# Eight-core encoder layer: block norms from sums over four tokens a partition, and a new order of VectorE's evacuations and taps

## What was changed

In iterations 0 to 18 the norms (input norms of blocks 3 to 15, latent norms of blocks 1 to 19) are computed in another form. The squares are now the stationary operand, four times with every fourth token, and a column of 1/dim is the moving one; one column of PSUM then holds the means of 128 tokens. VectorE adds epsilon to the 4 or 8 columns, GpSimd raises them to the power -0.5, SyncE stores them to DRAM as rows of 512, and loads the rows back to all 128 partitions. ScalarE's Ln and Exp remain for the other norms. In the same change, TensorE's first two gate pairs of a window stand ahead of the first two projections of a block, ScalarE's squares of the latents stand ahead of the gates' Exp, and VectorE evacuates a block's projections and multiplies the latent norms in between the taps of the convolution.

```diff
     ab_d = nc.dram_tensor("ab", [3 * NB + 2 * (-(-(CH + 1) // 512)), 2, 128, 4, 512], F32, kind="Internal").ap()
+    rows_d = nc.dram_tensor("rows", [5 * NB, 2, 512], F32, kind="Internal").ap()
     hf_d = nc.dram_tensor("hf", [4, 128, CH + 1], F32, kind="Internal").ap()
...
         LP = f32(192)
+        NRT = [LP[:, 104 + 8 * i:112 + 8 * i] for i in range(2)]
+        SHARE = LP[:, 120:122].bitcast(BF16)
         lam_o, flg_o, ba_o, bi_o = (PPL[n][0] for n in ("lam", "flg", "ba", "bi"))
...
         id_w, q_root, q_in, o_nrm, tr_mm = (sig(n) for n in ("id_w", "q_root", "q_in", "o_nrm", "tr_mm"))
+        row_e, row_r, row_st, row_in = bq_w, q_root, q_in, wy_in
         wkt_in, ident, h_mm, hs_ex, hd_w = (sig(n) for n in ("wkt_in", "ident", "h_mm", "hs_ex", "hd_w"))
...
+        def by_rows(i):
+
+            return [u for u in norms(i) if i >= 0 and u[1] < KB - 1]
+
+        def by_act(i):
+            return [u for u in norms(i) if u not in by_rows(i)]
+
         A_ITERS = range(-5, NL + 1)
-        nrm_no = {}
+        nrm_key = []
         for i in A_ITERS:
-            for u in norms(i):
-                nrm_no[u] = len(nrm_no)
-        nrm_key = {v: k for k, v in nrm_no.items()}
+            if by_rows(i):
+                nrm_key.append(("rows", i))
+            nrm_key += by_act(i)
+        nrm_no = {u: b for b, u in enumerate(nrm_key)}
+        by_row_of = {u: i for i in A_ITERS for u in by_rows(i)}
+
+        def row_cols(i):
+            whats = [u[0] for u in by_rows(i)]
+            return slice(0 if "ss" in whats else 4, 4 if whats == ["ss"] else 8)
+
+        def norm_in(e, *u):
+            if u in by_row_of:
+                i = by_row_of[u]
+                e.wait_ge(row_in.s, row_in.at(i, by_rows(i)[0][0]))
+            else:
+                e.wait_ge(nrm_rb.s, nrm_rb.at(*u))
+
+        def norm_bank_free(e, u):
+            b = nrm_no[u] - 2
+            if b >= 0:
+                last = nrm_key[b]
+                if last[0] == "rows":
+                    e.wait_ge(row_e.s, row_e.at(last[1]))
+                else:
+                    e.wait_ge(nrm_ln.s, nrm_ln.at(*last))
         a_tiles = []
...
                     sp.dma_start(out=STGY3, in_=w_in[:, 512:1280].rearrange("(k p) c -> p k c", p=128)).then_inc(wy_in.s, wy_in.tick16("w"))
+            def rows_store(w):
+                c = row_cols(w)
+                sp.wait_ge(row_r.s, row_r.at(w))
+                sp.dma_start(out=rows_d[w, c.start // 4:c.stop // 4, :].rearrange("g (p j) -> p g j", p=128),
+                             in_=NRT[w % 2][:, c].rearrange("p (g j) -> p g j", j=4)).then_inc(row_st.s, row_st.tick16(w))
+
+            def rows_load(w):
+                for what, k in by_rows(w)[::-1]:
+                    sp.wait_ge(row_st.s, row_st.at(w))
+                    if what == "ss":
+                        sp.wait_ge(pj_out.s, pj_out.at(k - 2, 5))
+                        out = rstd_of(k)
+                    else:
+                        sp.wait_ge(*((ckvn.s, ckvn.at(k - 1)) if k <= K1 else (cqn.s, cqn.at(k - 1, 1))))
+                        out = KRB
+                    sp.dma_start(out=out, in_=rows_d[w, 0 if what == "ss" else 1, :].partition_broadcast(128)).then_inc(
+                        row_in.s, row_in.tick16(w, what))
+
             for w in range(NL):
...
                 sp.dma_start(out=ab_d[w, 0, :, :, 0:n], in_=ta(w)[:, :, 0:n]).then_inc(a_st.s, a_st.tick16(w))
+                if by_rows(w):
+                    rows_store(w)
+                    rows_load(w)
                 sp.wait_ge(g_b.s, g_b.at(w))
...
             pool.memset(ONESB, 1.0)
+            for c, d in enumerate((D, 128, 256)):
+                pool.memset(SHARE[:, c:c + 1], 1.0 / d)
             pool.memset(ONESF, 1.0).then_inc(consts.s, consts.tick("all"))
...
                     x_block(i + 4)
+                if by_rows(i):
+                    c = row_cols(i)
+                    pool.wait_ge(row_e.s, row_e.at(i))
+                    pool.tensor_tensor(out=NRT[i % 2][:, c], in0=NRT[i % 2][:, c], in1=NEGH[:, 0:1].to_broadcast([128, c.stop - c.start]),
+                                       op=ALU.pow).then_inc(row_r.s, row_r.tick(i))
+                    pool.wait_ge(row_r.s, row_r.at(i))
                 if i == -4:
...
                     proj(i + 2, range(2, 6))
-                for u in norms(i):
-                    what, k = u
-                    b = nrm_no[u]
-                    if b >= 2:
-                        pe.wait_ge(nrm_ln.s, nrm_ln.at(*nrm_key[b - 2]))
-                    bank = ps[2 + b % 2]
+                if by_rows(i):
+                    norm_bank_free(pe, ("rows", i))
+                    bank = ps[2 + nrm_no["rows", i] % 2]
+                    for what, k in by_rows(i):
+                        if what == "ss":
+                            pe.wait_ge(xsq.s, xsq.at(k))
+                            parts, c = [XSQ3[:, kc, :] for kc in range(8)], 0
+                        elif what == "kv":
+                            pe.wait_ge(kvsq.s, kvsq.at(k))
+                            parts, c = [CKSQ[:, 0:512]], 1
+                        else:
+                            pe.wait_ge(kvsq.s, kvsq.at(k, 1))
+                            parts, c = [CKSQ[:, 0:512], CKSQ[:, 512:1024]], 2
+                        for j in range(4):
+                            o = j + (0 if what == "ss" else 4)
+                            for q, part in enumerate(parts):
+                                ins = pe.matmul(bank[:, o:o + 1], lhsT=part.rearrange("p (t j) -> p j t", j=4)[:, j, :], rhs=SHARE[:, c:c + 1],
+                                                start=(q == 0), stop=(q == len(parts) - 1))
+                        ins.then_inc(nrm_mm.s, nrm_mm.tick(what, k))
+                for what, k in by_act(i):
+                    norm_bank_free(pe, (what, k))
+                    bank = ps[2 + nrm_no[what, k] % 2]
                     if what == "kv":
...
                             ins = pe.matmul(bank[:, 0:n], lhsT=ONESB[:, 0:128], rhs=sq[:, kc, :], start=(kc == 0), stop=(kc == 7))
-                    ins.then_inc(nrm_mm.s, nrm_mm.tick(*u))
+                    ins.then_inc(nrm_mm.s, nrm_mm.tick(what, k))
+                if 0 <= i + 1 < NL:
+                    gates(i + 1, (0, 1))
                 if 0 <= i + 3 < KB:
...
                     proj(i + 3, range(2))
-                if 0 <= i + 1 < NL:
-                    gates(i + 1, (0, 1))
                 if i == NL - 2:
...
                 gate_branch(i + 2, (0, 1))
+                k = i + 1
+                if 0 <= k < K1:
+                    _, s, t0, n = blk(k)
+                    key0 = s * CH + t0
+                    if k >= 1:
+                        act.wait_ge(nrm_mm.s, nrm_mm.at("kv", k - 1))
+                    act.wait_ge(pj_out.s, pj_out.at(k, 4))
+                    act.activation(out=CKSQ[:, 0:n], in_=CK[k % 2], func=AF.Square).then_inc(kvsq.s, kvsq.tick(k))
+                    act.wait_ge(pj_out.s, pj_out.at(k, 5))
+                    act.activation(out=KT[0][0:32, key0:key0 + n], in_=T1[64:96], func=AF.Square).then_inc(krsq.s, krsq.tick(k))
+                elif K1 <= k < KB:
+                    n = blk(k)[3]
+                    act.wait_ge(nrm_mm.s, nrm_mm.at(*(("kv", k - 1) if k == K1 else ("cq", k - 1))))
+                    for c2 in range(2):
+                        act.wait_ge(pj_out.s, pj_out.at(k, 4 + c2))
+                        act.activation(out=CKSQ[:, c2 * 512:c2 * 512 + n], in_=CQ3[k % 2][:, c2, 0:n], func=AF.Square).then_inc(kvsq.s, kvsq.tick(k, c2))
                 if 0 <= i < NL:
+                    n = wins[i][3]
                     for ct in range(4):
...
                     squares(i + 3)
-                for u in norms(i):
+                for u in by_act(i):
                     what, k = u
...
                     act.activation(out=out, in_=out, func=AF.Exp, scale=-0.5).then_inc(nrm_rb.s, nrm_rb.tick(*u))
-                k = i + 2
-                if 0 <= k < K1:
-                    _, s, t0, n = blk(k)
-                    key0 = s * CH + t0
-                    if k >= 1:
-                        act.wait_ge(nrm_mm.s, nrm_mm.at("kv", k - 1))
-                    act.wait_ge(pj_out.s, pj_out.at(k, 4))
-                    act.activation(out=CKSQ[:, 0:n], in_=CK[k % 2], func=AF.Square).then_inc(kvsq.s, kvsq.tick(k))
-                    act.wait_ge(pj_out.s, pj_out.at(k, 5))
-                    act.activation(out=KT[0][0:32, key0:key0 + n], in_=T1[64:96], func=AF.Square).then_inc(krsq.s, krsq.tick(k))
-                elif K1 <= k < KB:
-                    n = blk(k)[3]
-                    act.wait_ge(nrm_mm.s, nrm_mm.at(*(("kv", k - 1) if k == K1 else ("cq", k - 1))))
-                    for c2 in range(2):
-                        act.wait_ge(pj_out.s, pj_out.at(k, 4 + c2))
```

(58 more changed lines are left out.)

## What the kernel has to compute

```python
def rms_norm(x, g):
    y = x * lax.rsqrt(jnp.mean(x * x, axis=-1, keepdims=True) + EPS)
    return y * g

h = rms_norm(x, attn_norm)
proj = h @ w_in                       # [x-branch | gate branch | c_q | c_kv | k_rope]
xr = proj[..., :OFF_Y]; yg = proj[..., OFF_Y:OFF_CQ]
xf = depthwise_conv(xr, lru_conv_w[0], lru_conv_b[0], 3, 0)    # width 4
r = sigmoid(block_diag(xf, w_a) + b_a); i = sigmoid(block_diag(xf, w_i) + b_i)
log_a = -8 * r * softplus(-lam); a = exp(log_a)
b = sqrt(-expm1(2 * log_a)) * (i * xf)
c_q  = rms_norm(proj[..., OFF_CQ:OFF_CKV], q_a_norm)     # 256 wide
c_kv = rms_norm(proj[..., OFF_CKV:OFF_KR], kv_a_norm)    # 128 wide
```

## The kernel as it stood

| | |
|---|---|
| time before, median of 3 (lowest to highest) | 2417.2 us (2416.27 to 2421.78) |
| the profiled execution's own time, and its span | 2407.69 us, 2406.0 us |
| busy shares of the span: PE, DVE, ACT, POOL | 81%, 70%, 76%, 23% |
| from 200 to 300 us, busy: PE, DVE, ACT, POOL | 69.38, 85.19, 89.52, 47.37 us |
| from 400 to 520 us, busy: PE, DVE, ACT, POOL | 85.93, 98.91, 114.12, 54.33 us |
| granted clock of TensorE, 200 to 300 us | 0.81 |
| share of the DMA engines, 200 to 300 us | 0.56 |

### Its profile

One profiled execution on the slowest core, in us unless ns is written; L12 is line 12 of the kernel. 1 busy time (PEld: TensorE's weight loads), 2 busy tenths in 40 slices (PEclk: granted clock), 3 DMA queues, 4 the chain that ended last, 5 costly groups with the idle time before them and its releaser, 6 DMA issues.

```text
span 2406.0 us, 52171 instructions; the slowest of 8 cores (2396.0 to 2406.0 us)
## 1 busy us (share of the span) xinstructions
PE 1950.2 (81%) x16917; PEld 1085.9 (45%) x16917; DVE 1694.1 (70%) x3338; ACT 1826.9 (76%) x2197; POOL 557.8 (23%) x530
## 2 busy tenths in 40 slices
PE   3667766752698888989899888898887699999997
PEld 1222222311355555555555555565443245555554
DVE  2797888887776766757575868611456499889986
ACT  3698889996699889999999999998456464444440
POOL 3444544443222211212121222200101010001100
PEclk9888888865699999999999999999999899999999
DMA  7445555626032322223233222160103043324406
GB/s 154 88 127 117 138 127 120 141 98 147 15 91 53 79 82 56 68 53 89 68 82 73 53 51 65 42 135 1 57 1 36 1 48 42 44 27 49 49 1 140
DMA packets 158468, 174.99 MB, mean 73 GB/s; under 512 B 64960, under 2 KB 131008, under 8 KB 156672
## 3 DMA queue, kind: packets, MB, share of 16 engines
q1 hardware_dynamic: 75152, 124.98, 18.5%
q0 software_dynamic: 83056, 46.67, 15.4%
HBM read 163.69 MB, written 54.61 MB: 91 GB/s over the span
## 4 chain that ended last, share of the span: by engine, by line
PE 34%; ACT 32%; DVE 15%; issue 12%; DMA 4%; POOL 2%; ACTq 1%; DVEq 1%; SPq 0%; POOLq 0%
ACT arena L1634 23%; PE psum L1444 9%; PE psum L1458 6%; PE psum L1223 4%; PE psum L1073 3%; DMA arena<-w_in 2%; DMA arena<-xt 2%; PE psum L1236 2%; DVE arena L2330 2%; ACT arena L1503 1%; DVE arena L1852 1%; PE psum L1395 1%; PE psum L1115 1%; PE psum L1375 1%; ACT arena L1535 1%
## 5 line engine op out<-in xcount | busy, mean ns | idle before, releaser
L1634 ACT ACTIVATE arena<-psum 128x1024 bf16<-128x1024 f32 x1024 | 988.4, 1023 | 52.7 <-PE psum L1223 47.6
L1223 PE MATMUL psum<-arena 96*128 96x512 bf16 x2048 | 615.3, 381 | 83.4 <-ACT arena L1634 57.1
L1236 PEld LDWEIGHTS psum<-arena 128*128 128x128 bf16 x8192 | 386.6, 98 | 251.8 <-issue 18.7
L1236 PE MATMUL psum<-arena 128*128 128x65 bf16 x8192 | 416.3, 193 | 4.3 <-DVE arena L2136 2.9
L1444 PE MATMUL psum<-arena 128*128 128x412 bf16 (+1 forms) x1760 | 323.9, 337 | 5.4 <-DVE arena L2330 2.4
L1742 ACT ACTIVATE arena<-psum,arena 128x410 f32<-128x410 f32 (+1 forms) x220 | 150.3, 692 | 230.8 <-PE psum L1444 197.4
L2330 DVE SCALAR_TENSOR_TENSOR arena<-psum,arena 128x410 f32<-128x410 f32 (+1 forms) x440 | 273.6, 642 | 27.3 <-ACT arena L1742 4.4
L879 POOL TENSOR_TENSOR arena<-arena 128x4 f32<-128x4 f32 x128 | 156.5, 1223 | 569.2 <-DVE arena L2090 569.2
L1073 PE MATMUL psum<-arena 128*128 128x512 bf16 (+1 forms) x1008 | 248.5, 406 | 30.7 <-DVE arena L1823 25.8
L1444 PEld LDWEIGHTS psum<-arena 128*128 128x128 bf16 x1760 | 169.3, 97 | 146.4 <-issue 14.0
L1223 PEld LDWEIGHTS psum<-arena 96*128 96x128 bf16 x2048 | 137.5, 97 | 166.9 <-issue 143.9
(11 more groups left out here) (252 smaller groups left out, 2740.3 us busy)
## 6 DMA issues: line engine op xcount, KB each, us to landing
ab<-arena SPq DMA_DIRECT2D x24, 1024.0 KB, 5.7
arena<-ab SPq DMA_DIRECT2D x48, 512.0 KB, 6.6
arena<-xt POOLq DMA_DIRECT2D x20, 1024.0 KB, 12.8
ab<-arena SPq DMA_DIRECT2D x16, 820.0 KB, 5.2
arena<-ab SPq DMA_DIRECT2D x32, 410.0 KB, 5.7
arena<-w_up POOLq DMA_DIRECT2D x44, 256.0 KB, 5.4
arena<-roots SPq DMA_DIRECT2D x35, 205.0 KB, 4.8
arena<-xt SPq DMA_DIRECT2D x4, 1640.0 KB, 9.8
```

Source lines behind the costliest of these rows:

```text
L1223: ins = pe.matmul(ps[2 * (i % 2) + half], lhsT=kt[0:96, t * 128:(t + 1) * 128], rhs=qt[0:96, q0 + 512 * half:q0 + 512 * (half + 1)], start ...
L1236: ins = pe.matmul(acc3(j // 4)[:, j % 4, 0:65], lhsT=PT[i % 4][:, 128 * j:128 * j + 128], rhs=vv3[:, t, 0:65], start=(t == 0 and j % 4 == ...
L1634: act.activation(out=PT[i % 4], in_=psum[:, b:b + 1024], func=AF.Exp).then_inc(ex.s, ex.tick(i))
```

## Measured

Run time went up by 3.6%.

The changed kernel took 2494.16 and 2509.57 us, against a median of 2418.18 us for the kernel before in four runs; the ratio is 1.0355, 95% interval 1.0318 to 1.0392, so about 85 us slower.

A forecast was written before the change was run, and what follows sets the result against it. The prediction took the ring through the row to bound first-stage blocks: 1.2 to 1.5 us less, times 13, is 17 us; 10 us more from later iterations gives 2417 - 27 = 2390 us, 8 times in 10 between 2364 and 2426.

The forecast's parts named there:

- This ring: First stage: VectorE's evacuations and taps, then the row's power, store and load, close in 24.5 to 25 us and set the block.
- the block without the wait: First stage: ScalarE's own ring, with some 4 us of its work removed and squares of 1.3 us added, closes in about 23.5 us.
- with semaphores about 10 us: First stage, behind the taps: power 1.2 us, store about 3 us (an estimate), load 4.8 us, with semaphores about 10 us.
- The six later iterations: ScalarE is the limit there; one norm and one load less saves 2 us each, 10 us in all after losses.
- The way to the other side: Slower case: blocks of 27.5 us, 13 times 1.3 us more, less 5 us later, end at 2429 us; slower has chance 0.26.
- Its first half: In the slower case, the store and load of the rows queue among megabyte transfers; with the narrow matmuls, 27.5 us a block.
- Its second half: In the slower case, narrow matmuls leave TensorE at its slower clock, so projections arrive late; with the queueing, 27.5 us a block.

## Afterwards

### Why the prediction was wrong

The forecast was 2390 us, 27 us faster; the kernel became some 85 us slower.

**The main cause.** VectorE could not begin to evacuate a block until the block's row of 1/sqrt had been made by GpSimd, stored to DRAM and loaded back, and that row could only start when VectorE had finished the taps of the iteration before. This ring took 30.9 us a block where a block had taken 26.2. When the same kernel read the rows of two iterations earlier (the late-read rows below), with every matmul, power and transfer still in place, it took 2405.9 us, and the blocks followed every 22 us (29.6 us where the angles of the rotary tables are computed as well). When the norms went back to ScalarE and only the new order stayed, it took 2405.8 us. So the work and the traffic of the rows cost nothing that could be measured, and gained nothing either.

**What was right.** The forecast named this ring as the one that would set the block, and it sized VectorE's part well: about 14 us from the first evacuation to the epsilon, measured 14.8 us. For the block without the wait it expected 23.5 us, set by ScalarE, once the sums, the Ln and Exp and the queue behind the projections were gone. With the late-read rows four blocks took 23.9 us each, one of them with angles. That ScalarE set them is not shown: VectorE was busy 90% of that stretch and ScalarE 82%. With the norms back on ScalarE and the new order alone, the blocks took 24.8 us.

**The step that failed: "with semaphores about 10 us"** for power, store and load. Measured from the epsilon to the next first evacuation: 16.1 us. By parts: the forecast started the power at once and gave it 1.2 us, the time of a power of 128x4 elsewhere in the kernel. In fact GpSimd first had an issue of the load of x (1.0 us) and a cast (1.7 us) to finish, and the power of 128x8 took 2.2 us, so that 5.3 us went by before the store was issued. The store, put at 3 us by an estimate, took 5.9 us until the load could be issued. The load and its issue took 4.9 us, close to the 4.8 us used. Two terms are thus short by 4 and 3 us, and the ring closes in 31 us in place of 24.5 to 25. Thirteen blocks with such a row, at 5 us each, are most of the 72 us that windows 0 to 14 lost. (The gain that the forecast took from its own terms, 26.2 less 24.5 to 25 us, is 1.2 to 1.7 us and not 1.2 to 1.5; this changes little.)

Why the store was slow was tested. A row's store is 4 KB in pieces of 16 bytes, and a 2 KB store of the same kind in the quiet attention stage landed in 1.4 us (median of 35). With the load of x cut to one eighth of its bytes, the row's store fell from 5.8 to 2.6 us and the kernel from about 2500 to 2455.3 us. The Trainium skill (DMA: Bandwidth & Descriptors, section "Anatomy of one DMA — SWDGE (gpsimd) path") gives a transfer issued from GpSimd a fixed cost of about 2 us, most of it the receipt of the write. The row's store, issued from SyncE, comes near this with 2.6 us beside the small load, but not with 5.8 us beside the large one, and the 2 KB store of the attention stage lies below it with 1.4 us; here the measurements decide. The same page of the Trainium skill (section "Queues, rings and completion order") says that each DMA engine takes turns between the queues that have work, one packet at a time. A small store beside a megabyte load would then wait for turns, which fits 5.8 against 2.6 us; no run tests this mechanism by itself.

**The three blocks of the rotary tables** are not a loss of their own, although they look like it. In them VectorE computes the angles behind the epsilon, ScalarE's sine waits for these (up to 18.1 us at once), and the next gates come behind the sine. From one Square of the gates (a ScalarE instruction, one a block) to the next they took 36.8, 39.5 and 38.5 us against 26.8, 27.0 and 27.8 us before, but the blocks just behind them only 23.9, 24.7 and 21.6 us. From first evacuation to first evacuation they took 31.9, 31.8 and 29.2 us, no more than their neighbours: the angles fill a part of the time in which VectorE would wait for the row (a wait of 2.3 us in place of 10). In the kernel with late-read rows, where this wait is gone, two such blocks took 31.3 and 30.7 us against 22.

**The six later iterations** were to save 2 us each. They lost: windows 14 to 21 took 139.9 us against 124.5. VectorE waits for the latents' rows there, 20.6 us in six waits. Their 2 KB stores took 5.0 to 5.9 us in the three iterations in which a load of x was issued just before, and 2.3 to 2.7 us in the three without.

**The way to the other side** was put at 27.5 us a block and 2429 us. Its first half, a row that queues among the megabyte transfers, was the true one, but too small. Its second half, narrow matmuls that keep TensorE at the slower clock, is refuted: in the kernel with late-read rows the granted clock was 0.84 with all the narrow matmuls in place. The 0.73 of the changed kernel came with TensorE standing idle 13 us in a block, so it goes with the ring and did not make it. In the block of 30.9 us VectorE waited 1.1 us for projections, so the slower clock can account for little of it.

**Repairing one part gave little.** With GpSimd's power moved ahead of two casts the kernel took 2486.5 us. The store landed in 3.1 us, but the row's load then took 8.3 us in place of 4.3. With the load of x issued behind the power it took 2516.2 us: store 2.2, load 8.1 us. Over the blocks of all eight cores, the median time from the epsilon to the next first evacuation was 15.9 us in the changed kernel, 15.6 us with the power ahead and 16.5 us with the load of x behind it, so what the store gained the row's load lost. With the small load of x it was 13.4 us, and with the power ahead as well 13.4 us again; that kernel took 2463.6 us, no better than without. What slows the row's load there is not settled: in the last kernel it was slow on the slowest core (7.6 us) with only 128 KB of x ahead of it. A second reason for the small gain is that the power, moved ahead, took 3.6 us in place of 2.2, beside a VectorE instruction of 2.3 us.

### What to carry to other kernels

When work is moved from a busy engine to a path through others, add up the whole way until the value comes back, from the end of the last operation that it needs to the first that needs it, with each engine's queue in program order and each hop's landing time while the big transfers run. If that way plus the work between is longer than the period, the period becomes their sum, however idle the engines are; look first for a way to hide it, by using the value later or starting it earlier, before making any hop faster. Here reading the rows two iterations late hid it, but scaled the blocks with the wrong sums; a kernel that forms the right sums early enough was not run. And ask what the move would give with the wait hidden: here nothing beyond the new order. A hop's time read from a quiet stage can be far too low: 1.4 us for a small store there, 5.8 us in this ring.

### What the runs showed of the hardware that was not expected

- A 4 KB store of 16-byte pieces took 2.3 to 2.7 us to land (medians of four kernels) with the 1 MB load of x issued behind it or cut to 128 KB, 5.8 us with that load in flight, and 7.0 us in the kernel with late-read rows, which had its transfers busy 0.72 of the time.
- The two hops traded time: store and load of the row took 5.7 and 4.3 us, or 3.1 and 8.3 us, or 2.2 and 8.1 us, in one block of three kernels that differ in whether the load of x is issued ahead of the row's store or behind it. The sum was 10 to 11.4 us in all three.
- Thirty-six matmuls with one moving column took 1.34 us together, against 3.4 us for the eight with 512 columns that the larger part of them replaced. TensorE was not what the sums cost.
- GpSimd's power took 2.2 us for 8 columns and 1.0 to 1.3 us for 4 (the same line of the changed kernel), nearly in proportion to the elements, although they are only a few per partition.
- GpSimd's instructions took longer beside VectorE's 128x2048 multiplication: a 128x512 cast 1.7 us against 0.7 us, the power of 8 columns 3.6 us against 2.2 us. That the one slows the other is read from the coincidence in the traces; no run tests it by itself.
